# Hybrid attention and MoE block on one core: gate and up biases loaded ahead of the output projection, and TensorE's pairs 3 to 11 as a loop with the pair's number in a register

## The chip, the cores and the metric

The kernel runs on one core of one Trainium2 chip. The metric is the device time of one execution in microseconds; the median of several runs is given. Times inside an execution come from one execution taken by the profiler.

## What is computed

One decoder block on 256 tokens of 1024 channels, all in float32. Cut to what matters:

```
h     = rmsnorm(x, norm1_w);  proj = h @ w_in          # 1024 x 5632, split in nine parts
y_a   = causal attention of 8 heads with rope
y_b   = hgrn2, a gated linear recurrence of 4 heads
mixed = sigmoid(gate_a) * (y_a @ moba_up) + sigmoid(gate_b) * (y_b @ hgrn_up)
x     = x + mixed @ w_out
h2    = rmsnorm(x, norm2_w)
logits = h2 @ router_w + router_b                      # top 4 of 32 experts, softmax over the 4
for each expert e: gu = h2 @ w_gate_up[e] + b_gate_up[e]        # 1024 x 2048
                   y  = (clip(up) + 1) * gate * sigmoid(1.702 gate) @ w_down[e] + b_down[e]
x     = x + sum over a token's experts of weight * y
out   = rmsnorm(x, final_norm_w)
```

Every expert gets some tokens, so the weights of all 32 experts (12 MB each) are read once: 403 MB.

## The kernel before

Five engines run programs of their own, written out by hand, with semaphores between them. The program has two parts.

The first part, up to about 220 us, is the mixer: projections, attention, recurrence, the output projection (`wo0`, `wo1`) and the router. Weights of this part come through three buffers `raw`, in the order of the list `LOADS`, on SP's DMA queue. An exact float32 product is made as three products of a rounded part and a rest ("hi" by ScalarE, "lo" by VectorE). The mixed activations are turned by TensorE in four chunks (`mT0` to `mT3`); ScalarE rounds each into `mix_hi` and VectorE forms the rest in `mix_lo`.

The second part is the mixture of experts. The experts go in 16 pairs, pair `j` holding experts 2j and 2j+1. A pair's weights are 12 slots of 2 MB in the tensor `W`: slots m = 0 to 3 are gate and up of the first expert, 4 to 7 of the second, 8 and 9 down of the first, 10 and 11 of the second. All 12 slots of `W` are taken by one pair, and SP reloads a slot for the next pair when TensorE has used it (`used`, L508 on). Pairs 1 and 2 are loaded slot by slot, later ones two slots in one transfer (`load_unit`, L471), and of the last pair the slots from 4 on singly again (`by_slots`, L435); its last two slots come in five pieces (L540 to L547). The first pair's loads stand between the loads of the first part.

TensorE's order within a pair (`pair`, L1862): gate and up of the first expert (`gate_up`, L1779), with the biases added by two matmuls of `pick` and `bias_parts` (L1798); the weighted sums of the former pair into the accumulators (`combine`, L1750: for each of two token tiles two matmuls, L1753); the turned selectors (`selector_T`, L1881); the turned activations (`act_T`, L1822); gate and up of the second expert; down of the first (`down`, L1839); the second's activations turned; the next pair's tokens gathered by a selection matrix (`gather`, L1733); down of the second. In pair 12 the residual is added as well (L1859). In the last pair the former pair's sums stand within its first gate-up, behind the second slot. TensorE's program is written out for all pairs. After pair 12 it reads the largest number of tokens of an expert and branches: the other branch handles more than 64 tokens and isn't taken here.

VectorE (`pair`, L1276) drains gate and up, limits them and multiplies (`activate`, L1253), builds the selectors `selw` (L1236) and `sel` (L1227), drains turned activations (L1274) and gathered tokens (L1250). ScalarE takes the sigmoid (L845) and drains y (L850, L851). Both run this part as a loop.

The biases of gate and up: ScalarE issues four loads of 128 KB (L830) to `bias_raw`, a page of `M`, after the squares of the second norm, rounds them into `bias_parts` (L833), and VectorE forms the rest (L1296), which sets `bias_ready`. TensorE's first bias matmul waits for it. ScalarE then loads `b_down` (L840). The end: the final weights are loaded into `FW` once `x_free` is set (L559), the accumulators are normed and stored.

The semaphore waits of TensorE on loads are in `arrived` (L1759), the wait of the first bias matmul here:

```
if s == 2:
    if opening:
        pe.wait_ge(bias_ready, 1)
    for half in range(2):
        mm(gu[half][:], pick[:, b]..., bias_parts[:, 512 * half:512 * half + 512], ...)
```

## Time and profile before

| what | us |
|---|---|
| median of 3 runs (lowest, highest) | 1134.02 (1131.09, 1135.79) |
| the profiled run | 1131.64 |
| its span, first instruction to last | 1129.8 |
| TensorE's matmuls busy in the span | 1080.0 (96%) |
| VectorE, ScalarE busy | 348.5 (31%), 223.1 (20%) |
| DMA engines busy with SP's queue | 92.3% of the span |
| TensorE's granted clock, mean | 0.993 of full speed |

A busy TensorE isn't the same as a TensorE that sets the pace: the ends of its matmuls are modelled, and where weights come late its idle time is small beside its work. Which of the two sets the pace is read by stretches: a pair's time, what TensorE waited for in it, and what the DMA moved meanwhile.

### The profile page before, as it was taken

Reading aid. Unit: us, or ns where it says so; the run is one execution under the profiler, and the core shown is the slowest. Engines: PE = TensorE matmul, PEld = TensorE weight load, DVE = VectorE, ACT = ScalarE, POOL = GpSimd, SP = SyncE. Lnnn points to the kernel's source line nnn. Section 1 sums busy time; section 2 is a strip of 40 time slices with the busy share of each in tenths; the row PEclk is TensorE's granted clock in tenths of the full one; section 3 lists DMA queues with packets and bytes.
Section 4 is the critical chain, followed back from the end, with each engine's and each line's share of the span. In section 5 each row is a group of like instructions: output and inputs, shape, how many; then the busy total and the mean of one; then the engine's idle time right before and its main releaser. Section 6 shows DMA issues by size and latency. Waiting matters only on the chain.

```text
span 1129.8 us, 14618 instructions
## 1 busy us (share of the span) xinstructions
PE 1080.0 (96%) x6237; PEld 529.0 (47%) x6237; DVE 348.5 (31%) x686; ACT 223.1 (20%) x354; POOL 47.9 (4%) x38
## 2 busy tenths in 40 slices
PE   7999999999999999999998989898989899999997
PEld 7889888734343434434343424343343434343432
DVE  4994887432213032222222212120303022222112
ACT  6645774211010101010101010100010101010102
POOL 0392000000000000000000000000000000000000
PEclk9999999999999999999999999999999999999999
DMA  9548549899999999999999999999999999999995
GB/s 318 194 150 319 203 164 363 319 413 425 428 429 437 426 431 432 432 429 431 430 430 431 433 429 429 432 434 429 428 434 433 429 428 430 434 430 425 430 423 205
DMA packets 35797, 439.23 MB, mean 389 GB/s; under 512 B 2916, under 2 KB 5752, under 8 KB 20504
## 3 DMA queue, kind: packets, MB, share of 16 engines
q1 hardware_dynamic: 34624, 437.23, 92.3%
q10 hardware_dynamic: 1112, 1.08, 0.3%
q8 instruction: 51, 0.84, 0.3%
q14 instruction: 10, 0.08, 0.0%
HBM read 437.25 MB, written 1.05 MB: 388 GB/s over the span
## 4 chain that ended last, share of the span: by engine, by line
PE 67%; DMA 21%; DVE 2%; another core or an unknown queue 1%; issue 1%; ACT 0%; DVEq 0%; SPq 0%
PE PS L1779 30%; PE PS L1839 15%; DMA W<-in_w_gate_up_dram 13%; DMA W<-in_w_down_dram 8%; PE PS L1733 3%; PE PS L1753 3%; PE PS L1822 2%; PE PS L1440 2%; PE PS L1444 2%; PE PS L1447 2%; PE PS L1798 1%; PE PS L1426 1%; PE PS L1859 1%; DVE w_lo L454 0%
## 5 line engine op out<-in xcount | busy, mean ns | idle before, releaser
L1779 PE MATMUL PS<-W,M 128*64 128x512 f32 x2048 | 462.2, 603 | 24.6 <-DMA W<-in_w_gate_up_dram 15.9
L1779 PEld LDWEIGHTS PS<-W,M 128*64 128x64 f32 x2048 | 146.4, 138 | 310.2 <-issue 281.1
L1839 PE MATMUL PS<-W,M 128*64 128x512 f32 x1024 | 226.4, 594 | 8.3 <-DMA W<-in_w_down_dram 8.2
L1258 DVE TENSOR_SCALAR M<-PS 128x256 f32<-128x256 f32 x64 | 27.2, 425 | 528.2 <-PE PS L1779 528.2
L1839 PEld LDWEIGHTS PS<-W,M 128*64 128x64 f32 x1024 | 74.5, 137 | 146.0 <-issue 144.1
L845 ACT ACTIVATE M<-M 128x256 f32<-128x256 f32 x64 | 26.7, 418 | 489.1 <-DVE M L1258 489.1
L850 ACT COPY M<-PS 64x512 f32<-64x512 f32 x31 | 18.0, 579 | 266.2 <-PE PS L1839 266.2
L1274 DVE COPY M<-PS 128x512 f32<-128x512 f32 x32 | 22.1, 692 | 126.7 <-PE PS L1822 126.7
L1733 PE MATMUL PS<-M,X 128*128 128x128 f32 x480 | 57.6, 278 | 0.0
L1753 PE MATMUL PS<-M,SELT 128*128 128x512 f32 x120 | 55.5, 605 | 0.0
L1733 PEld LDWEIGHTS PS<-M,X 128*128 128x128 f32 x480 | 54.7, 192 | 1.0
L612 POOL TENSOR_SCALAR W<-W,SMALL 128x512 f32<-128x512 f32 x1 | 1.9, 1855 | 1021.8 <-DVE SMALL L1342 1021.8
L1822 PEld LDWEIGHTS PS<-CST,M 64*64 64x64 f32 x1024 | 32.3, 134 | 17.6 <-issue 13.7
L1268 DVE TENSOR_TENSOR M<-M 128x256 f32<-128x256 f32 x64 | 38.6, 603 | 4.9 <-ACT M L845 2.7
L1822 PE MATMUL PS<-CST,M 64*64 64x64 f32 x1024 | 36.7, 221 | 1.3 <-DVE M L1268 1.3
L1753 PEld LDWEIGHTS PS<-M,SELT 128*128 128x128 f32 x120 | 21.6, 189 | 33.7 <-issue 33.7
L454 DVE TENSOR_TENSOR w_lo<-raw,hi_a 128x2048 fp32r<-128x2048 f32 (+1 forms) x16 | 32.6, 2055 | 11.3 <-ACT hi_a L651 11.3
L1250 DVE TENSOR_TENSOR M<-PS,SMALL 128x512 f32<-128x512 f32 x32 | 22.1, 692 | 33.9 <-PE PS L1733 32.6
L1444 PE MATMUL PS<-w_lo,hT_hi 128*128 128x512 f32 x128 | 31.7, 389 | 0.0
L1264 DVE SCALAR_TENSOR_TENSOR M<-M 128x256 f32<-128x256 f32 x64 | 27.2, 425 | 2.2
L651 ACT CAST hi_a<-raw 128x2048 fp32r<-128x2048 f32 (+1 forms) x16 | 26.6, 1696 | 4.4 <-DMA raw<-in_w_in_dram 2.7
L1262 DVE TENSOR_SCALAR M<-PS 128x256 f32<-128x256 f32 x64 | 26.7, 417 | 0.0
(265 smaller groups left out, 840.7 us busy)
## 6 DMA issues: line engine op xcount, KB each, us to landing
W<-in_w_gate_up_dram SPq DMA_DIRECT2D x50, 4096.0 KB, 47.9
W<-in_w_down_dram SPq DMA_DIRECT2D x24, 4096.0 KB, 48.4
W<-in_w_gate_up_dram SPq DMA_DIRECT2D x28, 2048.0 KB, 17.8
W<-in_w_down_dram SPq DMA_DIRECT2D x14, 2048.0 KB, 18.6
raw<-in_w_in_dram SPq DMA_DIRECT2D x10, 2048.0 KB, 8.8
raw<-in_w_out_dram SPq DMA_DIRECT2D x2, 2048.0 KB, 10.6
W<-in_w_down_dram SPq DMA_DIRECT2D x3, 1024.0 KB, 45.9
raw<-in_w_in_dram SPq DMA_DIRECT2D x2, 1024.0 KB, 8.9
```

What stands on the lines that cost most here:

```text
L454: tensor_tensor(raw_part(what, j, lo=True), raw_part(what, j), hi_part(PIECES[n][3]), ALU.subtract).then_inc(lo_ready[PIECES[n][2]], 1)
L845: nc.scalar.activation(sg, gate[b], ACT.Sigmoid, scale=ALPHA).then_inc(sigm_ready, 1)
L1258: v.tensor_scalar(gate[b], g2[:, :, 0], LIMIT, None, ALU.min).then_inc(gate_ready, 1)
L1262: v.tensor_scalar(up[b], g2[:, :, 1], LIMIT, -LIMIT, ALU.min, ALU.max).then_inc(gu_drained, 1)
L1264: v.scalar_tensor_tensor(out=up[b], in0=up[b], scalar=1.0, in1=gate[b], op0=ALU.add, op1=ALU.mult).then_inc(up_ready, 1)
L1268: v.tensor_tensor(act[b].rearrange("p (c q) -> p q c", c=8)[:, 32 * half:32 * half + 32, :], up[b].rearrange("p (q c) -> p q c", c=8), sg. ...
L1444: mm(ps[:], hi[:, k, rows], w_l[:, k], start=False, stop=False)
L1733: ins = mm(dst[:, P * a:P * a + P], hidden(tt, 4 * part + a), sel[:, tt, :], start=(tt == 0), stop=(tt == TT - 1))
L1753: ins = mm(acc[tt][n][:], selT[:, P * tt:P * tt + P], Y[:, 512 * n:512 * n + 512], start=False, stop=True, skip_group_check=True)
L1779: ins = mm(gu[half][64 * g:64 * g + 64, :], hTe[:, k, tok], gu_slot[slot][:, kk, c:c + 512], start=(k == 0), stop=(k == KD - 1))
L1822: ins = mm((gu[1] if b else multi)[rows, cols], act[b][rows, cols], ident[rows, rows], start=True, stop=True)
L1839: ins = mm(dst[64 * n:64 * n + 64, :], actT[b][:, 4 * kh + k, :], dn_slot[slot][:, k, 512 * n:512 * n + 512], start=(kh == 0 and k == 0), ...
```

## The change

Four things are changed.

1. The gate and up biases are loaded by SP instead of ScalarE, ahead of the load of `wo0` and behind a wait for `ya1`; `bias_raw` is another page (one of `W`). ScalarE rounds them between the second and the third mixed chunk, VectorE forms the rest ahead of the last chunk. `mix_lo` is split in two halves in different pages, which makes room. The load of `b_down` no longer waits for `bias_ready`. TensorE's first bias matmul waits for a semaphore `pick_ready` too.
2. TensorE's pairs 3 to 11 are one loop body with the pair's number in a register. Waits whose count hangs on the pair are made with registers. The body has one more turned block (a transpose) ahead of each `act_T`, which the code has for every pair with a number in a register.
3. In the last pair the former pair's sums are split: the first token tile stays within the first gate-up, the second comes behind it. VectorE builds the last pair's `selw` ahead of the activation.
4. All slots of the last pair are loaded singly.

The diff, cut to its core:

```
-        bias_raw = mpage(1)
+        bias_raw = mpage(7)
...
-            return not first_round or j < 3 or j == PAIRS - 1 and m >= 4
+            return not first_round or j < 3 or j == PAIRS - 1
...
+                if what == "wo0":
+                    filled(sp, "ya1")
+                    for x in range(4):
+                        sp.dma_start(bias_raw[E * x:E * x + E, :],
+                                     A["b_gate_up"][0].rearrange("e (g n) -> g e n", g=2)[x % 2]).then_inc(bias_loaded, 16)
...
             for j in range(4):
                 filled(se, f"mT{j}")
-                st.did(nc.scalar.copy(mixed_chunk(mix_hi, j), turned_mix(j)), mix_hi_ready)
+                st.did(nc.scalar.copy(mixed_chunk(j), turned_mix(j)), mix_hi_ready)
+                if j == 1:
+                    se.wait_ge(bias_loaded, 64)
+                    st.did(nc.scalar.copy(bias_parts, bias_raw), bias_hi_ready)
...
-            b_gu = A["b_gate_up"][0].rearrange("e (g n) -> g e n", g=2)
-            for x in range(4):
-                se.dma_start(bias_raw[E * x:E * x + E, :], b_gu[x % 2]).then_inc(bias_loaded, 16)
-            filled(se, "lg1")
-            se.wait_ge(bias_loaded, 64)
-            st.did(nc.scalar.copy(bias_parts, bias_raw), bias_hi_ready)
             se.wait_ge(lgmax_ready, 1)
...
-            se.wait_ge(bias_ready, 1)
             se.dma_start(DN_B, A["b_down"][0]).then_inc(moe_small_loaded, 16)
...
             mixed_lo(2)
+            ve.wait_ge(bias_hi_ready, 1)
+            st.did(v.tensor_tensor(bias_parts[2 * E:4 * E], bias_raw[2 * E:4 * E], bias_parts[2 * E:4 * E], ALU.subtract),
+                   bias_ready)
             mixed_lo(3)
...
             def pair(p, e, last=False):
+                if last:
+                    select_weighted(e)
                 activate(p * 2, 0, 0)
-                select_weighted(e)
                 if not last:
+                    select_weighted(e)
                     select(e + 2)
...
                 if m % 2 == 0:
-                    pe.wait_ge(slot_loaded[m], r * (16 * PAIRS) + 16 * (j + 1))
+                    pe.wait_ge(slot_loaded[m], 16 * (j + 1) if isinstance(r, int) else r * (16 * PAIRS) + 16 * (j + 1))
+                elif not isinstance(j, int):
+                    return slot
...
                 def former_sums(s):
                     if s == 1:
                         pe.wait_ge(y_ready, i + 1)
-                        ins = combine()
-                        if only:
-                            ins.then_inc(x_free, 1)
+                        combine([0])
...
-                    if not final:
-                        pe.wait_ge(y_ready, i + 1)
-                        combine()
+                    pe.wait_ge(y_ready, i + 1)
+                    ins = combine([1] if final else range(TT))
+                    if only:
+                        ins.then_inc(x_free, 1)
...
-            for j in range(PAIRS - 3):
-                pair(0, j, residual=(j == PAIRS - 4))
+            for j in range(3):
+                pair(0, j)
+            with pe.Fori(3, PAIRS - 4) as j:
+                pair(0, j)
+            pair(0, PAIRS - 4, residual=True)
```

Where instructions move, in the order of each engine's program. TensorE at the seam between two middle pairs, before: the last down of a pair (L1839) and the first matmuls of the next pair's gate-up (L1779).

```order
L1839 MATMUL PS<-W,M 64x512 [waits slot_loaded10,y_ready,actT_ready]
L1839 MATMUL PS<-W,M 64x512 x15
L1779 MATMUL PS<-W,M 64x512 [waits gu_drained,slot_loaded0,hTe_ready]
L1779 MATMUL PS<-W,M 64x512
L1779 MATMUL PS<-W,M 64x512 [waits gu_drained]
L1779 MATMUL PS<-W,M 64x512 x13
```

The same engine now, the head of the loop (L1790 is the gate-up matmul, L1930 the loop) and its foot:

```order
L1930 UNCONDITIONAL_BRANCH
L1930 ISA
L1772 ISA [waits hTe_ready]
L1802 ISA [waits slot_loaded0]
L1790 MATMUL PS<-W,M 64x512 [waits gu_drained]
L1790 MATMUL PS<-W,M 64x512
L1802 REGISTER_ALU
L1790 MATMUL PS<-W,M 64x512 [waits gu_drained]
L1790 MATMUL PS<-W,M 64x512 x13
```

```order
L1851 MATMUL PS<-W,M 64x512 [waits slot_loaded10,y_ready,actT_ready]
L1851 MATMUL PS<-W,M 64x512 x15
L1930 REGISTER_ALU
L1930 COMPARE_AND_BRANCH
```

Waits that were part of a matmul have become instructions of their own, and a compare-and-branch stands where the next pair followed.

TensorE in the last pair, before: the former pair's sums (L1753) behind the second slot, and the selectors (L1881) straight behind gate and up.

```order
L1753 MATMUL PS<-M,SELT 128x512 [waits y_ready]
L1753 MATMUL PS<-M,SELT 128x512 x3
L1779 MATMUL PS<-W,M 64x512 [waits slot_loaded2]
L1779 MATMUL PS<-W,M 64x512 x7
L1798 MATMUL PS<-bias_parts,pick 128x512 x2
L1779 MATMUL PS<-W,M 64x512 x8
L1881 MATMUL PS<-CST,M 128x128 [waits selw_ready]
```

And now (L1762 are the sums, L1810 the biases, L1891 the selectors):

```order
L1762 MATMUL PS<-M,SELT 128x512 [waits y_ready]
L1762 MATMUL PS<-M,SELT 128x512
L1790 MATMUL PS<-W,M 64x512 [waits slot_loaded2]
L1790 MATMUL PS<-W,M 64x512 x7
L1810 MATMUL PS<-bias_parts,pick 128x512 x2
L1790 MATMUL PS<-W,M 64x512 [waits slot_loaded3]
L1790 MATMUL PS<-W,M 64x512 x7
L1762 MATMUL PS<-M,SELT 128x512 [waits y_ready]
L1762 MATMUL PS<-M,SELT 128x512
L1891 MATMUL PS<-CST,M 128x128 [waits selw_ready]
```

Two of the four sums have moved behind the last two slots of gate and up.

## Rows read from the trace of the kernel before

**Rows 1.** The page: the span, and GB/s in 40 equal slices.

```profile
span 1129.8 us, 14618 instructions
...
GB/s 318 194 150 319 203 164 363 319 413 425 428 429 437 426 431 432 432 429 431 430 430 431 433 429 429 432 434 429 428 434 433 429 428 430 434 430 425 430 423 205
```

**Rows 2.** Busy time by stretch, each one pair: stretch, length, engines, PEclk, DMA share, GB/s.

```profile
382.46:435.36 52.90, 52.90 (x304) 21.42 (x302) 11.58 (x29) 5.65 (x10) 0.00 (x0) 1.00 1.00 431
656.07:714.30 58.23, 55.25 (x302) 22.36 (x302) 11.58 (x29) 5.59 (x11) 0.00 (x0) 0.97 1.00 431
890.70:956.46 65.76, 60.50 (x311) 23.21 (x311) 11.57 (x29) 7.72 (x13) 0.00 (x0) 1.00 1.00 429
956.46:1009.40 52.94, 52.94 (x295) 22.04 (x297) 11.57 (x29) 3.20 (x7) 0.00 (x0) 0.97 1.01 434
1009.40:1067.09 57.69, 55.23 (x313) 22.13 (x309) 11.56 (x29) 6.02 (x11) 0.00 (x0) 1.00 1.00 430
```

**Rows 3.** The chain that ended last, in pair 14: start, us, what.

```profile
999.52 48.06 DMA W<-in_w_down_dram
1047.72 7.09 PE PS L1839 x32
```

**Rows 4.** Timeline, start and us: branches of TensorE, ScalarE and SP.

```profile
956.46 2.12 PE L1779 MATMUL PS<-W,M 128*64 128x512 f32 x6 [2.68 <-issue]
...
277.29 0.58 ACT L851 COPY M<-PS 64x512 f32<-64x512 f32 x1
277.89 1.28 ACT L845 ACT_TABLE_LOAD   x1
...
1089.75 0.34 SPq L559 DMA_DIRECT2D X<-in_final_norm_w_dram  x1
```

**Rows 5.** Busy time by stretch at the stream's start, columns as in rows 2.

```profile
215.00:220.00 5.00, 4.84 (x38) 4.00 (x37) 3.05 (x16) 0.00 (x0) 0.00 (x0) 1.00 1.05 358
220.00:225.00 5.00, 5.00 (x25) 1.72 (x26) 0.89 (x2) 0.00 (x0) 0.00 (x0) 1.00 1.01 331
```

**Rows 6.** Line 467 from 210.9 to 216 us: ns, starts; issue to landing.

```profile
L467 SPq DMA_DIRECT2D W<-in_w_down_dram x2: 328/380/433, 211.4 to 214.7; - x2
L467 SPq DMA_DIRECT2D W<-in_w_gate_up_dram x1: 328/328/328, 211.0 to 211.0; - x1
...
DMA to landing us min/median/max: 8.6/15.9/18.6
```

**Rows 7.** Timeline: the biases, and the places to which they move.

```profile
185.46 0.59 ACT L801 CAST mix_hi<-PS 128x512 fp32r<-128x512 f32 x1 [3.02 <-PE PS L1590]
...
190.17 0.69 DVE L1140 TENSOR_TENSOR mix_lo<-PS,mix_hi 128x512 fp32r<-128x512 f32 x1 [2.99 <-ACT mix_hi L801]
...
212.82 1.77 ACTq L830 DMA_DIRECT2D M<-in_b_gate_up_dram  x4
...
227.31 1.05 ACT L833 CAST bias_parts<-M 128x1024 fp32r<-128x1024 f32 x1 [14.20 <-DMA M<-in_b_gate_up_dram]
...
228.39 1.22 DVE L1296 TENSOR_TENSOR bias_parts<-M,bias_parts 64x1024 fp32r<-64x1024 f32 x1 [7.45 <-ACT bias_parts L833]
...
230.40 0.74 PE L1798 MATMUL PS<-bias_parts,pick 128*128 128x512 f32 x2
```

**Rows 8.** The last pair: timeline of TensorE, then line 546's last two issues.

```profile
1074.11 3.70 PE L1753 MATMUL PS<-M,SELT 128*128 128x512 f32 x8
...
1086.67 0.44 PE L1881 MATMUL PS<-CST,M 128*128 128x128 f32 x2 [1.03 <-DVE M L1236]
1088.42 1.15 PE L1822 MATMUL PS<-CST,M 64*64 64x64 f32 x32 [1.31 <-DVE M L1268]
...
1108.71 10.52 PE L1839 MATMUL PS<-W,M 128*64 128x512 f32 x48
...
L546 SPq DMA_DIRECT2D W<-in_w_down_dram x2: 4227/4238/4249, 1074.9 to 1079.2; - x2
...
DMA to landing us min/median/max: 36.9/38.4/39.9
```

34 lines of the change are left out of this document (18 added, 16 removed).

## The prediction

> **What bounds the kernel now.** I read the page first: the span is 1129.8 us, and the row of GB/s per slice is uneven up to about 226 us (slices of 28 us; 164 in the sixth) and then stands near 430 until the last slice but one [rows 1]. From there on the transfers of the expert weights fill the DMA engines. Next I read the stretches that hold one pair each [rows 2]. Pair 3 (382.46 to 435.36) takes 52.90 us and TensorE is busy in all of it; this is a pair at TensorE's own speed. Pair 8 (656.07 to 714.30) takes 58.23 us at the same 431 GB/s: here TensorE has eaten the lead that the loads had, and goes at the pace of the DMA. So one pair costs TensorE 52.9 us and the DMA 58.2 us, and between pair 3 and the end TensorE has time to spare.
>
> The chain of waits tells where TensorE is last released by a transfer: the w_down load that ends at 1047.6 us, followed by the matmuls at 1047.72 in pair 14 [rows 3]. From there to the end TensorE runs nearly without a gap, but the transfers are only a little ahead of it. The last piece of weights is issued at 1079.2 and takes 36.9 us, so it lands at 1116.1; the final block of 24 matmuls (48 records) runs from 1108.71 for 10.52 us, so its last two matmuls, which need that piece, start at about 1118.4 [rows 8]. The margin is 2.3 us. The end of this kernel is thus the stream of weights plus a tail in which TensorE and stream are almost level.
>
> **The biases' move.** Before, ScalarE issues four loads of 128 KB at 212.82 and waits for them until 227.31 [rows 7]. They take no time from TensorE: their last step on VectorE ends at 229.61, and TensorE's bias matmuls follow its earlier ones at 230.40 in their turn [rows 7]. What they take is DMA time just where the stream begins: 358 and 331 GB/s with the DMA engines fully busy, against 431 later [rows 2, 5]. Three loads of weights of 2 MB stand in this stretch; from their issue and landing times they land at 219.6 (211.0 + 8.6), 227.3 (211.4 + 15.9) and 233.3 (214.7 + 18.6) [rows 6]. At the steady pace such a load takes a twelfth of 58.23 us, 4.85 us. The steps are 7.7 and 6.0 us: 2.8 and 1.15 us too long. The first step lies wholly under the bias loads, the second after them. From below the saving is the bytes alone, 0.52 MB at 430 GB/s, 1.2 us; from above both excesses, 4.0 us. I take the 2.8 us of the first step, since it is the one that the biases overlap. The stream is never empty later on: at 223.6 it had a load in hand that lands at 233.3, and 2.8 us less of that leaves enough.
>
> Afterwards the loads stand on SP's queue ahead of wo0's load, behind the wait for ya1, at about 156 us, in a slice at 164 GB/s [rows 1]; nothing there is short of DMA time, so I cost them at nothing. If that cover were gone, wo0's load would be later by their 1.2 us. ScalarE's rounding of the bias (1.05 us) now stands between the second and the third mixed chunk, where it idled 3.02 us, and VectorE's difference (1.22 us) ahead of the last chunk, where it idled 2.99 us [rows 7]: nothing either. The small b_down load moves ahead too and stays in the stretch; nothing gained. All of this shifts the stream, and with it TensorE's release at 1047.6, by 2.8 us.
>
> **The last pair.** Before, all four sums of pair 14 (8 records, 3.70 us) stand within the first gate-up, and after it TensorE idles 1.03 us for VectorE's selectors (L1236) and 1.31 us for the activation (L1268) [rows 8]. Now two of the four sums, 1.85 us, fill that hole, and VectorE builds the selectors before it. The activation chain sets off 1.85 us earlier; the two sums and the transposes take 1.85 + 0.44 us, about what the chain needs. So the 2.3 us of idle time go. The margin to the last piece of weights is the same 2.3 us, so all of it just fits: 2.3 us, and from below 1.5 if a piece is later than it was. The first four loads of this pair come one by one now, which lets its first matmuls start no later. The release of x moves behind the sums, to about 1085 us, but SP issues the load of the final weights only at 1089.75 [rows 4], so this costs nothing.
>
> **The loop.** TensorE's pairs 3 to 11 become nine passes of one body. It adds per pass two transposes (two such cost 0.44 us [rows 8], I take 0.4), some nine register instructions and waits of their own, and a branch back over 156 matmuls. Nothing in the trace shows TensorE branching back. The nearest rows: its own jump over the other branch of the If, ahead of pair 13, showed 2.68 us in which it waited for nothing (it contains reading a register from memory); SP's way through the same If, from the end of its last weight issue at 1083.4 to 1089.75, took 6.3 us; ScalarE's small loop goes back in 0.02 us (277.87 to 277.89) [rows 4, 8]. The engine and the kind of code are nearest to the 2.68, so I take 2.7, and keep 0 and 6.3 for the range. For the register instructions there is no row; they are at least nothing, since they are issued while matmuls are queued, and at most a part of the 2.68; I take 0.3. Together 3.4 us a pass, 0.4 to 7.0.
>
> Against this stands TensorE's spare time. Without waits pair 12 would start at 382.46 + 9 x 52.90 = 858.6; it starts at 890.70, 32.1 us later. Pair 13 has none (52.94), pair 14 has 57.69 - 52.9 = 4.8 us, nearly all before 1047.7 [rows 2, 3]; pair 12 I leave out, since it carries the residual sums and the jump. That is 36.9 us, less the 2.8 by which the stream comes earlier, 34.1 us, or 3.8 us a pass. So 3.4 is hidden, narrowly: the cost shows only above 3.8 us a pass, then nine times. The slots come free later as well, but TensorE still frees a pair in 56.3 us where the DMA needs 58.2, and it does so behind a queue that already holds loads; the stream doesn't run dry.
>
> Here a rule of the Trainium skill speaks against the change. "Runtime: NRT & Kernel Launch", Instruction fetch mechanics, says that a taken branch whose target isn't in the small window of prefetched code stalls for a fetch by DMA, and that kernels therefore prefer full unrolling. The trace's 2.68 us agree that a far jump costs microseconds, and the 0.02 of the small loop that a near one doesn't; what a jump back over this body costs no row shows. "Advanced Engine Details and Errata", Control Flow Timing, gives a compare-and-branch about 108 ns; by that alone a pass would cost under 1 us and the sum would be the same, as it is hidden.
>
> **The sum.** 2.8 + 2.3 = 5.1 us off the span: 1124.7 us. The profiled run took 1131.64 us, 1.8 more than its span, but the median of the runs is 1134.02 and the mean of all four 1133.1, 3.3 above the span. I set the forecast by that mean: 1124.7 + 3.3 = 1128.
>
> **Rivals.** (A) The branch back costs more than the spare time. Place: the head of each pass; it decides from 3.8 us a pass. For it: SP's 6.3 us, and that the 2.68 us may be the visible rest of a longer stall, the matmuls in the queue having covered its start. They would cover as much in the loop, though, and the 2.68 include a register's load. Price: at 5 us a pass 9 x 1.2 = 11 us later than the forecast, 1139; at 7.0 us, 29 us, 1157. By the skill's rule of the stalling branch, which has no figure there, this is the case that would follow if a fetch under full DMA load takes as long as on SP. Chance 0.18. (B) The early part gives only the bytes back, 1.2 us or less, because what slowed the loads at 215 to 240 us is something else (the second long step had no bias beside it), and the last pair 1.5 to 2.3 us: 2.7 to 3.5 us in all, 1130. Chance 0.24. (C) The stream gains both excess steps, 4.0, and the tail 2.3: 6.3 us, 1127. It is the upper side of the forecast and not apart in kind. Chance 0.20, with 0.38 for the forecast itself.
>
> **How the numbers follow.** About 0.5%, 5.7 us, is what a measurement of this kernel can tell from no change. The forecast's 5.1 us lies just inside; with the scatter of the runs about two fifths of its 0.38 and nearly all of (C) come out beyond it, 0.35. Slower by over 0.5% is most of (A), 0.16. The rest, 0.49, is no difference that can be told. The range leaves out the dear half of (A) and the edge of (C): 1123 to 1138.
>
> **What would show it.** In the changed kernel's trace the bias matmuls wait for nothing and the weights' landings near 227 and 233 us come 3 to 4 us earlier; the pairs 3 to 11 take 52.9 us plus the pass's cost until the lead is used up, and 58.2 after; a gap ahead of the first gate-up matmul of each pass is the branch. TensorE's release by a transfer in pair 14 lies near 1045; if no transfer releases it in pairs 9 to 14, (A) has come about. In the last pair the idle time ahead of L1881 and L1822 (before's lines) is under 0.5 us. What would prove me wrong: pairs of over 56.7 us from pair 3 on; or landings no earlier than before.

## The result, and the profile after

The changed kernel takes 1123.27 us (median of four runs, 1122.79 to 1123.45) against 1133.86 us for the kernel before on the same chip (1131.09 to 1135.79). The ratio is 0.9903, 95% interval 0.9884 to 0.9922: 10.6 us faster, where 5.1 us off the span and 1128 us were forecast. The profiled spans are 1121.6 and 1129.8 us, 8.2 us apart; nearly all of the other 2.4 us comes from the profiled run of before, which at 1131.64 us lies 2.2 us under the median here.

The page of the changed kernel: span, GB/s in 40 slices, and the DMA queues (packets, MB, share of 16 engines). Queue q8 brings TensorE's own instructions.

```profile
span 1121.6 us, 14718 instructions
...
GB/s 312 203 152 303 223 156 394 316 427 428 428 427 435 430 432 429 431 430 431 432 431 430 436 431 435 431 431 430 430 430 432 432 429 434 430 430 430 424 426 250
...
q8 instruction: 32, 0.52, 0.2%
```

On the page of before the same line reads:

```profile
q8 instruction: 51, 0.84, 0.3%
```

So 19 packets of 16 KB are missing. The prediction has no term for this line, and it turns out to hold a third of the result.

Busy time by stretch, changed kernel, columns as in [rows 2]: two stretches at the stream's start, then pairs 2, 3, 7 and 13.

```profile
215.00:220.00 5.00, 4.84 (x38) 4.11 (x38) 2.89 (x17) 0.72 (x3) 0.00 (x0) 1.00 1.02 436
220.00:225.00 5.00, 5.00 (x28) 2.03 (x28) 2.07 (x7) 0.00 (x0) 0.00 (x0) 1.00 1.01 390
330.13:383.03 52.90, 52.90 (x304) 21.42 (x302) 11.58 (x29) 5.64 (x10) 0.00 (x0) 1.00 1.02 435
383.03:436.38 53.35, 53.35 (x307) 21.69 (x304) 11.59 (x29) 5.64 (x10) 0.00 (x0) 1.00 1.00 430
596.39:654.70 58.31, 57.02 (x320) 23.00 (x318) 11.57 (x29) 8.08 (x13) 0.00 (x0) 1.00 1.00 432
952.56:1008.57 56.01, 56.01 (x304) 22.59 (x306) 11.57 (x29) 3.20 (x7) 0.00 (x0) 0.95 1.00 430
```

Pair 3, the loop's first pass, takes 53.35 us against 52.90 us for the written-out pair 2: 0.45 us for the body's extra transposes and everything else in it. At the stream's start the rates are 436 and 390 GB/s, where they were 358 and 331 [rows 5].

The issues of weights there (ns, starts) and their time from issue to landing, changed kernel:

```profile
L473 SPq DMA_DIRECT2D W<-in_w_down_dram x2: 328/380/433, 211.9 to 215.3; - x2
L473 SPq DMA_DIRECT2D W<-in_w_gate_up_dram x1: 328/328/328, 211.6 to 211.6; - x1
...
DMA to landing us min/median/max: 7.2/12.4/14.1
```

They land at 218.8 (211.6 + 7.2), 224.3 (211.9 + 12.4) and 229.4 us (215.3 + 14.1); before it was 219.6, 227.3 and 233.3 [rows 6]. The steps are now 5.5 and 5.1 us instead of 7.7 and 6.0. The third load lands 3.9 us earlier.

The chain that ended last, changed kernel (start, us, what): the last place at which a transfer releases TensorE is no longer in pair 14 [rows 3] but in pair 12, at 894.08.

```profile
845.31 48.73 DMA W<-in_w_gate_up_dram
894.08 5.06 PE PS L1790 x16
...
1042.74 6.87 PE PS L1851 x32
...
1061.47 6.87 PE PS L1790 x32
```

(The residual sums stand in this chain too, in pair 12, as 7.16 us from 908.32.) Event by event, before and after: TensorE's release by the third gate-up load of pair 12, 900.37 and 894.08 (6.3 us earlier); the first down of pair 14, 1047.72 and 1042.74 (5.0); the start of pair 15, 1067.09 and 1061.47 (5.6); the end of the kernel, 1129.8 and 1121.6 (8.2). The last pair thus adds 2.6 us. Its timeline on TensorE, changed kernel:

```profile
1078.01 1.98 PE L1762 MATMUL PS<-M,SELT 128*128 128x512 f32 x4
1079.83 0.38 PE L1891 MATMUL PS<-CST,M 128*128 128x128 f32 x2
1080.14 1.15 PE L1834 MATMUL PS<-CST,M 64*64 64x64 f32 x32
...
1100.43 10.60 PE L1851 MATMUL PS<-W,M 128*64 128x512 f32 x48
```

No bracket with idle time stands behind these rows: the waits of 1.03 and 1.31 us [rows 8] are gone. The last issues of w_down, changed kernel:

```profile
L557 SPq DMA_DIRECT2D W<-in_w_down_dram x5: 3299/4240/4242, 1058.1 to 1074.3; - x5
...
DMA to landing us min/median/max: 35.6/41.6/44.3
```

The last piece is issued at 1074.3 and lands after 35.6 us, at 1109.9. The final block starts 8.28 us earlier than in [rows 8], so its last two matmuls start at about 1118.4 - 8.3 = 1110.1. The margin of 2.3 us has shrunk to 0.2: TensorE and stream end level.

### The profile page after: what moved, and what is told of

Same layout as the page of the kernel before. It is cut to its first block, busy times and chain, and to the rows that moved or that the text cites. A ratio compares the mean times of both kernels' runs of the same rounds, so it can differ in the third digit from the quotient of the medians.

```text
span 1121.6 us, 14718 instructions
## 1 busy us (share of the span) xinstructions
PE 1087.0 (97%) x6255; PEld 529.9 (47%) x6255; DVE 348.6 (31%) x686; ACT 222.7 (20%) x354; POOL 47.8 (4%) x38
## 4 chain that ended last, share of the span: by engine, by line
PE 68%; DMA 22%; DVE 2%; issue 1%; ACT 0%; DVEq 0%; SPq 0%
PE PS L1790 31%; DMA W<-in_w_gate_up_dram 22%; PE PS L1851 14%; PE PS L1742 3%; PE PS L1762 3%; PE PS L1834 2%; PE PS L1449 2%; PE PS L1453 2%; PE PS L1456 2%; PE PS L1810 2%; PE PS L1435 1%; PE PS L1871 1%; DVE w_lo L460 0%; PE PS L1864 0%; PE PS L1702 0%
## 5 line engine op out<-in xcount | busy, mean ns | idle before, releaser
L1790 PE MATMUL PS<-W,M 128*64 128x512 f32 x2048 | 465.8, 607 | 19.2 <-DMA W<-in_w_gate_up_dram 13.7
L1790 PEld LDWEIGHTS PS<-W,M 128*64 128x64 f32 x2048 | 145.1, 139 | 309.7 <-issue 288.4
L1762 PE MATMUL PS<-M,SELT 128*128 128x512 f32 x120 | 55.8, 606 | 0.0
L1742 PEld LDWEIGHTS PS<-M,X 128*128 128x128 f32 x480 | 54.7, 192 | 1.0
L1762 PEld LDWEIGHTS PS<-M,SELT 128*128 128x128 f32 x120 | 21.5, 189 | 34.0 <-issue 34.0
```

Source lines behind the costliest of these rows:

```text
L1742: ins = mm(dst[:, P * a:P * a + P], hidden(tt, 4 * part + a), sel[:, tt, :], start=(tt == 0), stop=(tt == TT - 1))
L1762: ins = mm(acc[tt][n][:], selT[:, P * tt:P * tt + P], Y[:, 512 * n:512 * n + 512], start=False, stop=True, skip_group_check=True)
L1790: ins = mm(gu[half][64 * g:64 * g + 64, :], hTe[:, k, tok], gu_slot[slot][:, kk, c:c + 512], start=(k == 0), stop=(k == KD - 1))
```

## The experiments

Times are medians, ratios to the kernel before on the same chip with their 95% intervals. All kernels are made from the changed one or from the one before, and "releases" means the starts of TensorE's third gate-up slot in pairs 7 to 12, where it waits about 2.5 us for a transfer in nearly all kernels. The spans come from one execution each.

| kernel | us | ratio (interval) | q8 packets | span us |
|---|---|---|---|---|
| unrolled | 1126.1 | 0.9943 (0.9929 to 0.9956) | 51 | 1123.9 |
| bias_only | 1129.17 | 0.9966 (0.9952 to 0.9979) | 51 | 1127.4 |
| last_only | 1130.0 | 0.9978 (0.9969 to 0.9987) | 51 | 1127.7 |
| loop_only | 1129.18 | 0.9968 (0.9956 to 0.998) | 32 | 1128.7 |
| after_again | 1122.85 | 0.9913 (0.9899 to 0.9926) | 32 | 1121.3 |
| body4 | 1127.84 | 0.9952 (0.9939 to 0.9966) | 54 | 1126.0 |
| body3 | 1127.63 | 0.9954 (0.9941 to 0.9968) | 57 | 1125.2 |
| no_singly | 1123.24 | 0.9913 (0.9898 to 0.9929) | 32 | 1122.6 |
| half_loop | 1124.75 | 0.9932 (0.9919 to 0.9946) | 41 | 1122.7 |
| biases_again | 1127.13 | 0.9952 (0.9938 to 0.9966) | 32 | 1125.4 |
| bytes_again | 1125.05 | 0.9932 (0.9918 to 0.9945) | 32 | 1123.3 |
| residual_early | 1123.29 | 0.9919 (0.9906 to 0.9933) | 30 | 1121.0 |
| body2 | 1124.4 | 0.9933 (0.992 to 0.9947) | 37 | 1122.3 |
| packets15 | 1123.5 | 0.9926 (0.9912 to 0.9939) | 32 | 1121.7 |
| packets30 | 1123.59 | 0.9928 (0.9914 to 0.9941) | 32 | 1121.8 |
| pool_code | 1143.62 | 1.0096 (1.0081 to 1.0112) | 32 | 1141.4 |
| pool_half | 1130.56 | 0.998 (0.9971 to 0.9989) | 32 | 1128.8 |
| five_out | 1126.01 | 0.995 (0.9934 to 0.9967) | 44 | 1123.9 |

### The parts one by one

**unrolled** is the changed kernel with pairs 3 to 11 written out.

```
-            with pe.Fori(3, PAIRS - 4) as j:
-                pair(0, j)
-            pair(0, PAIRS - 4, residual=True)
+            for j in range(PAIRS - 3):
+                pair(0, j, residual=(j == PAIRS - 4))
```

> The changed kernel with TensorE's pairs 3 to 11 written out again; biases and last pair as changed. Theory S (the stream's early start and the last pair are all of the 10.6 us): as the changed kernel, within 1 us, so 10 to 11 us faster than before; pairs 3 to 5 take 52.9 instead of 53.3 us. Theory L (the loop gives a part, since its code isn't loaded again in each pass: 0.52 MB of instructions moved instead of 0.84 MB): 1 to 3 us slower than the changed kernel, 7.5 to 9.5 us faster than before, with 0.84 MB of instructions in its trace and the releases by transfers in pairs 8 to 12 later by as much.

**bias_only** is the kernel before with the first of the four edits alone.

```
-        bias_raw = mpage(1)
+        bias_raw = mpage(7)
...
+                if what == "wo0":
+                    filled(sp, "ya1")
+                    for x in range(4):
+                        sp.dma_start(bias_raw[E * x:E * x + E, :],
+                                     A["b_gate_up"][0].rearrange("e (g n) -> g e n", g=2)[x % 2]).then_inc(bias_loaded, 16)
...
-            for x in range(4):
-                se.dma_start(bias_raw[E * x:E * x + E, :], b_gu[x % 2]).then_inc(bias_loaded, 16)
```

> The kernel before with the moved biases alone. Theory S: the stream lands 3.4 to 4 us earlier from 227 us on, and as the tail follows it, the kernel is 3.5 to 5 us faster than before. Theory B (only the bytes count): 1.2 us faster. In both the last pair keeps its two waits of 1.0 and 1.3 us.

**last_only** is the kernel before with the third and the fourth, the last pair's sums, selectors and single slots.

```
-                        ins = combine()
-                        if only:
-                            ins.then_inc(x_free, 1)
+                        combine([0])
...
+                    ins = combine([1] if final else range(TT))
```

> The kernel before with the split sums, VectorE's selectors ahead and the last pair loaded singly, no more. Both theories: the hole of 2.3 us ahead of the turned activations goes, but the last piece of weights lands at 1116.1 us as before, so the gain is 2.2 to 3.2 us. If the margin to the last piece were narrower than I read it, under 1.5 us.

**loop_only** is the kernel before with the loop.

```
-            for j in range(PAIRS - 3):
-                pair(0, j, residual=(j == PAIRS - 4))
+            for j in range(3):
+                pair(0, j)
+            with pe.Fori(3, PAIRS - 4) as j:
+                pair(0, j)
+            pair(0, PAIRS - 4, residual=True)
```

> The kernel before with the loop of nine passes alone. Theory S: no difference, within 0.5 us, and 0.44 us more per pass until the lead is used up. Theory L: 1 to 3 us faster, 0.52 MB of instructions moved. Were the branch back dear, a gap would stand ahead of the first gate-up matmul of each pass; in the changed kernel's trace there is none.

Measured: the loop alone makes the kernel 0.32% faster, the biases 0.34%, the last pair 0.22%. Their sum is 0.88%, and the whole change has 0.97 and, in a second set of runs, 0.87%. The parts add up, and the loop, which I had at no gain, is as large as either of the others. Without the loop the other parts make 0.57% (unrolled), 6.5 us: the forecast's 5.1 us was a little low for these parts, and half of the whole because it had nothing for the loop. The span of loop_only is only 1.1 us shorter than that of before; its profiled run, at 1130.47 us, is the slowest of six. Its release in pair 12 is 2.75 us earlier, at 897.62 against 900.37.

The trace of last_only shows why this part stops at 2.35 us (1132.35 - 1130.0; by the ratio it is 2.5 us). TensorE's timeline, its rows with idle time in the last block:

```profile
1101.18 3.65 PE L1841 MATMUL PS<-W,M 128*64 128x512 f32 x16 [0.19 <-DMA W<-in_w_down_dram]
1113.39 3.65 PE L1841 MATMUL PS<-W,M 128*64 128x512 f32 x16 [0.29 <-DMA W<-in_w_down_dram]
```

With the stream where it was, the hole of 2.34 us vanishes, and the pieces of w_down become what TensorE waits for: the margin of 2.3 us was eaten exactly, as the prediction said.

In bias_only the releases stand at 603.31 and 896.34 where before has 607.44 and 900.37: 4.1 and 4.0 us earlier, while the kernel's time is 3.2 us shorter and its last pair still has both waits:

```profile
1082.64 0.44 PE L1889 MATMUL PS<-CST,M 128*128 128x128 f32 x2 [1.04 <-DVE M L1246]
1084.39 1.41 PE L1830 MATMUL PS<-CST,M 64*64 64x64 f32 x32 [1.31 <-DVE M L1278]
```

### The branch back, and bodies of other sizes

The foot of the loop's first pass and the head of the second, TensorE's timeline of the changed kernel:

```profile
429.29 7.09 PE L1851 MATMUL PS<-W,M 128*64 128x512 f32 x32
436.21 10.47 PE L1790 MATMUL PS<-W,M 128*64 128x512 f32 x48
```

7.09 us from 429.29 ends at 436.38, behind the start of the next row (the ends are modelled). There is no gap. The branch back costs nothing that can be seen. The kernels with two, three and four pairs in a body ask where that ends.

```
-            with pe.Fori(3, PAIRS - 4) as j:
-                pair(0, j)
+            with pe.Fori(3, PAIRS - 4, 3) as j:
+                for s in range(3):
+                    pair(0, j + s)
```

**body3** is this one. **body4** and **body2** step by four and by two, with pair 11 written out behind the loop.

> The changed kernel with three pairs in the body, three passes: some 1900 instructions, 120 KB. Theory L: if that is kept, 0.60 to 0.65 MB of instructions and 0.5 to 1 us slower than the changed kernel; if not, 0.84 MB and 2 to 3 us slower. Theory R: as the changed kernel.

> The changed kernel with four pairs in the loop's body: two passes over pairs 3 to 10, pair 11 written out. Theory L (it is the instructions not loaded again that give the gain): four pairs are some 2500 instructions, 160 KB; if that is more than TensorE keeps, all is loaded as if written out, 0.84 MB, and the kernel is 2 to 3 us slower than the changed one, as the unrolled one. If the body is still kept, one body less is loaded four times: 0.68 MB and 1 to 1.5 us slower. Theory R (what helps is that waits are instructions of their own, or the transposes, whatever is loaded): as the changed kernel. A gap ahead of pair 7 would show what a branch back to code that isn't kept costs.

> The changed kernel with two pairs in the body, four passes over pairs 3 to 10, pair 11 written out: some 1260 instructions, 80 KB. If TensorE keeps the body, as it does with one pair: four bodies in the loads instead of two, some 37 packets, and 0.5 to 1.2 us slower than the changed kernel, no gap at a branch back. If it doesn't keep it, as with three and four pairs: over 50 packets, gaps of 2 to 3 us ahead of pairs 5, 7 and 9, and 4 to 5 us slower.

TensorE's idle time at the seam, body3 ahead of pair 6:

```profile
545.52 12.22 PE L1790 MATMUL PS<-W,M 128*64 128x512 f32 x48 [3.15 <-issue]
```

and body4 ahead of pair 7:

```profile
598.53 4.93 PE L1790 MATMUL PS<-W,M 128*64 128x512 f32 x21 [2.27 <-issue]
```

The branch back over three or four pairs costs 2.3 to 3.2 us of idle time, and in body3 the first gate-up runs slower behind it (12.22 us instead of 10.3 to 10.5), its first 10.45 us at a mean granted clock of 0.84. That is the price I had taken from the If's jump, 2.7 us. Over one pair or two it costs nothing: body2 has no such gap. These stalls fall where TensorE has time to spare, so they aren't what makes the kernels slower: in body3 the release in pair 12 is 3.9 us later than in after_again (897.59 against 893.73), and so is the end. The count of packets tells the two cases apart: 51 with all written out, 32 with a body of one pair, 37 with one of two, but 57 and 54 with bodies of three and four. A body of one or two pairs is loaded once and kept, one of three is loaded anew in every pass. From 440 to 922 us the changed kernel's queues (packets, MB, share) read

```profile
q1 hardware_dynamic: 7112, 207.13, 100.3%
q8 instruction: 1, 0.02, 0.0%
```

and those of before, from 440 to 960 us,

```profile
q1 hardware_dynamic: 7674, 223.61, 100.0%
q8 instruction: 22, 0.36, 0.3%
```

A pair is loaded with some 2.5 packets of 16 KB (22 in 520 us, pairs of 58.3 us), about 40 KB. So 80 KB of code are kept and 120 KB are not. Where between them the bound lies was not tried.

### Where the loop's gain comes from

**half_loop** keeps pairs 3 to 7 as a loop and writes 8 to 11 out.

```
-            with pe.Fori(3, PAIRS - 4) as j:
-                pair(0, j)
+            with pe.Fori(3, 8) as j:
+                pair(0, j)
+            for j in range(8, PAIRS - 4):
+                pair(0, j)
```

> The changed kernel with pairs 3 to 7 as the loop (five passes) and 8 to 11 written out. Theory L (each packet of instructions that isn't loaded gives some 0.18 us, 3.4 us for the 19 packets between the unrolled and the changed kernel): four of eight bodies are loaded again, 41 to 42 packets, so 1.5 to 2 us slower than the changed kernel. Theory T (the gain hangs on the late pairs, where TensorE waits for transfers): the whole 3.4 us lost, since the loop covers only the early pairs.

It lies between the two, with 41 packets, at 0.9932. Its releases, TensorE's timeline:

```profile
777.02 5.08 PE L1790 MATMUL PS<-W,M 128*64 128x512 f32 x16 [2.58 <-DMA W<-in_w_gate_up_dram]
...
836.86 3.65 PE L1790 MATMUL PS<-W,M 128*64 128x512 f32 x16 [0.90 <-DMA W<-in_w_gate_up_dram]
...
895.14 5.35 PE L1790 MATMUL PS<-W,M 128*64 128x512 f32 x16 [2.58 <-DMA W<-in_w_gate_up_dram]
```

With the one before, at 718.74, the steps are 58.28, 59.84 and 58.28 us: the stream does not lose a little in each pair that brings code, it loses 1.5 us once. The kernels with all pairs written out have the same thing (before: 782.39 to 842.10, 59.71 us; unrolled: 778.26 to 837.98, 59.72), and so have body3 (twice) and body4. With the packets that queue q8 had brought by each release (the queue's count from 0 to that time) a pattern appears:

| kernel | step of 59.7 to 59.8 us | q8 packets by its start and end |
|---|---|---|
| half_loop | 777.02 to 836.86 | 26, 28 |
| before | 782.39 to 842.10 | 35, 38 |
| unrolled | 778.26 to 837.98 | 35, 38 |
| bias_only | 778.27 to 838.05 | 35, 38 |
| last_only | 781.99 to 841.80 | 35, 38 |
| body4 | 720.55 to 780.21 | 35, 38 |
| body3 | 661.46 to 721.20 | 33, 38 |
| body3 | 837.84 to 897.59 | 43, 46 |

In the kernels that had 28 packets before the release in pair 7 (before, unrolled) the releases are already 1.2 to 1.3 us late (pair 7: before 607.44, loop_only 606.16; pair 8: unrolled 661.61, half_loop 660.46). The steps fit the 28th, 36th and 44th packet, eight apart, wherever in time they fall. That gives a forecast which the last kernel was made for: with pairs 7 to 11 written out, the 28th goes a pair earlier.

```
-            with pe.Fori(3, PAIRS - 4) as j:
-                pair(0, j)
+            with pe.Fori(3, 7) as j:
+                pair(0, j)
+            for j in range(7, PAIRS - 4):
+                pair(0, j)
```

> Pairs 3 to 6 as the loop, pairs 7 to 11 written out; all else as in the changed kernel. What is asked is how TensorE's code packets (16 KB each) cost the stream its time. Over the earlier runs TensorE's release by the third gate-up load of a pair is 58.3 us after the last one, but for single steps of about 59.8, and these stand where 28, 36 or 44 packets have gone, wherever in time that is: with pairs 8 to 11 written out (28 packets by 836.9) at 836.86. Theory 'stair' (every eighth packet costs about 1.4 us, those between nothing): here the 28th packet goes a pair earlier, at about 770 us, so the releases are 660.5, 718.7, then 778.5 (the step), 836.8, 895.1; 43 packets in all, the 36th behind 895 and no 44th, so the time is that of the kernel with pairs 8 to 11 written out, ratio 0.993. Theory 'a price for each packet' (0.18 us): the releases drift by 0.4 us a pair from pair 7 on, 777.4, 836.1, 894.8, with no step of 1 us, ratio 0.9935. Theory 'something at that place in the stream or in pair 11': the step stays between 777 and 836.9.

TensorE's releases in **five_out**:

```profile
660.19 5.35 PE L1790 MATMUL PS<-W,M 128*64 128x512 f32 x16 [2.58 <-DMA W<-in_w_gate_up_dram]
...
718.46 5.31 PE L1790 MATMUL PS<-W,M 128*64 128x512 f32 x16 [2.57 <-DMA W<-in_w_gate_up_dram]
...
778.28 3.65 PE L1790 MATMUL PS<-W,M 128*64 128x512 f32 x16 [0.88 <-DMA W<-in_w_gate_up_dram]
...
836.58 5.35 PE L1790 MATMUL PS<-W,M 128*64 128x512 f32 x16 [2.59 <-DMA W<-in_w_gate_up_dram]
...
894.85 5.35 PE L1790 MATMUL PS<-W,M 128*64 128x512 f32 x16 [2.58 <-DMA W<-in_w_gate_up_dram]
```

The steps are 58.27, 59.82, 58.30 and 58.27 us, and the step is where the stair put it, a pair earlier than in half_loop, with 26 packets by 718.46 and 28 by 778.28. Each release lies about 0.3 us or less from what was written down; a price for each packet and a fault of the place are both out. The time came out at 0.995 instead of 0.993, the span at 1123.9 us against 1122.7 us; the intervals of the two kernels overlap. The expectation had 43 packets and no 44th, but the trace has 44, and the 44th stands behind 1106 us, among the last pieces of weights. TensorE waits 1.87 us for such a piece at 1109.66, where half_loop, with 41 packets, waits 0.33 us at 1108.44. That is the further 1.2 us: one more step, at the very end.

The steps behind pair 12 can be seen as well, in the kernels that a transfer of w_down releases in pair 14. From the release in pair 12 to this one it is 147.3 us in before, unrolled and body4 (the 44th packet lies between), in five_out (the 36th), and in no_singly and body2 (the 28th): 147.30 to 147.36 us. In residual_early (below), where the count only goes from 21 to 26, it is 146.00 us.

For the whole kernel the stair gives this: the changed one ends with 32 packets, the one before with 51, so it has the step at 28 alone, late, and those at 36 and 44 fall away, 2 x 1.45 = 2.9 us. Measured are 3.2 us for loop_only and, by medians from different chips, 2.8 to 3.3 us for the changed kernel (1123.27 and 1122.85) against unrolled (1126.1).

The kept traces show how the steps come about. Each load of weights reports its landing in 16 parts. The first part to land stays on a beat of 9.71 us (the time of one load of 4 MB) through every step; what moves is a single part with each packet of code. Half_loop, loads in order, with the times of the last eight parts behind the first:

| first part lands | q8 packets so far | last eight parts, us behind the first |
|---|---|---|
| 637.55 | 21 | 1.49, 1.53, 1.60, 1.64, 1.75, 1.77, 3.34, 3.43 |
| 705.53 | 23 | 1.63, 1.65, 1.75, 1.80, 3.04, 3.10, 3.35, 3.44 |
| 773.52 | 26 | 1.71, 3.01, 3.08, 3.14, 3.17, 3.33, 3.36, 3.45 |
| 812.37 | 27 | 3.01, 3.08, 3.14, 3.18, 3.27, 3.34, 3.37, 3.45 |
| 822.08 | 28 | 3.01, 3.08, 3.14, 3.18, 3.27, 3.33, 3.36, 5.00 |
| 890.06 | 31 | 3.15, 3.20, 3.28, 3.34, 4.55, 4.67, 4.91, 5.03 |

The first eight parts lie within 0.75 us all the time. Each packet makes one of the other eight later by about 1.5 us, a different one each time, and it stays late. While the lap isn't full, the last part of a load doesn't move, and neither does TensorE. The 28th packet falls on a part that is already the latest, and the whole load is complete 1.55 us later. In the changed kernel, with no packet from 440 to 910 us, the sixteen times hardly move (the last part stays 3.4 to 3.6 us behind the first).

### Is it code as such, or any small packet?

**packets15** and **packets30** take the changed kernel and let ScalarE issue one or two copies of 16 KB in each of its fifteen pairs, from one DRAM tensor to another.

```
             with se.Fori(0, E // 2 - 1) as p:
                 pair(p)
+                for x in range(2):
+                    se.dma_start(out[0, bass.ds(p * 8 + 4 * x, 4), :].rearrange("(o a) n -> o (a n)", o=1),
+                                 A["w_out"][0, 4 * x:4 * x + 4, :].rearrange("(o a) n -> o (a n)", o=1)).then_inc(packets_done, 16)
```

> The changed kernel in which ScalarE also copies 16 KB from one place of DRAM to another in each of its fifteen passes (into rows of the output that are written over at the end). Theory L1 (packets of that size that ride on single DMA engines are what the written-out code costs, and the loop saves them): 15 of them cost about as much as 15 packets of instructions, 2 to 3 us. Theory L2 (the written-out code costs in another way, the packets are only its sign): 0.57 us for bytes at 430 GB/s, at most 1 us.

> The same with two such copies a pass, thirty in all. Theory L1: 4 to 6 us slower than the changed kernel, twice the former. Theory L2: 1.1 us, at most 2.

They didn't test what they were made for, packets as large as those of code. The queue of these copies in packets30, which brings 920 packets in the changed kernel:

```profile
q10 hardware_dynamic: 1880, 1.05, 0.3%
```

960 more packets for 30 copies are 32 each, small ones. Twice the copies change nothing (1123.5 and 1123.59 us on the same chip), and against the changed kernel the medians are 0.2 to 0.7 us longer; by the ratios, which carry the scatter of the kernel before, it is 1.5 to 2.8 us. The release in pair 12 stands at 894.00 in packets30 and at 894.08 in the changed kernel. The same bytes as in 15 more packets of code, cut small, thus cost the stream nothing that can be seen. The bytes alone are not what counts.

**pool_code** and **pool_half** add code on another engine: GpSimd writes zeros of 32 x 1 into an unused corner, 324 and 156 writes beside each of fifteen pairs, written out.

```
+            for q in range(PAIRS - 1):
+                pool.wait_ge(sel_ready, q + 1)
+                for x in range(27):
+                    for c in range(3):
+                        for r0 in range(0, P, 32):
+                            ins = nc.gpsimd.memset(SMALL[r0:r0 + 32, 29 + c:30 + c], 0.0)
+                    st.did(ins)
+                    st.settle()
```

> The changed kernel in which GpSimd, idle in the experts' part, writes zeros into three unused columns, 324 small writes beside each of fifteen pairs, written out: some 4900 more instructions, 0.31 MB, about the 19 packets that TensorE's loop saves. Nothing waits for them. Theory L1 (packets of instructions among the weights cost time, whoever's they are, because each rides on one DMA engine): 2.5 to 4 us slower than the changed kernel, with the transfers that release TensorE in pairs 7 to 12 later by as much. Theory L2 (TensorE's loop helps in another way, for instance by TensorE not waiting for its own code): within 1 us of the changed kernel.

> The same with 156 writes beside each pair, about 9 packets. Theory L1: 1 to 2 us slower than the changed kernel. Theory L2: within 0.5 us of it.

GpSimd's code comes by q14, with 10 packets in the changed kernel and 29 in pool_half; in pool_code:

```profile
q14 instruction: 48, 0.39, 0.1%
```

38 packets of 8 KB make the kernel some 20 us slower (1143.62 against 1122.85 to 1123.6), and 19 make it 7 us slower. The releases of pool_code:

```profile
552.58 5.21 PE L1798 MATMUL PS<-W,M 128*64 128x512 f32 x16 [2.56 <-DMA W<-in_w_gate_up_dram]
...
792.33 3.65 PE L1798 MATMUL PS<-W,M 128*64 128x512 f32 x16 [2.56 <-DMA W<-in_w_gate_up_dram]
```

Four pairs take 239.75 us, so one takes 59.94 us on average instead of 58.3. TensorE waits for transfers as before, so it is the stream that is slower, and by 1.6 us a pair for 2.5 packets. This is dearer than TensorE's code by far (by the kernel's time 0.5 us a packet against 0.17 for the 19 of unrolled), and no stair. Pair by pair it follows the count of q14 packets:

| kernel | q14 packets between two releases | time between them, us | over 58.29 us |
|---|---|---|---|
| pool_half | 1 | 58.94, 58.95, 58.97 | 0.65 to 0.68 |
| pool_half | 2 | 59.60 | 1.31 |
| pool_code | 2 | 59.59, 59.61 | 1.30 to 1.32 |
| pool_code | 3 | 60.26, 60.27, 60.28 | 1.97 to 1.99 |

Each packet costs 0.65 us. GpSimd makes the same number of writes in every pair, and 156 and 324 writes with two packets each cost the same, so it is the packets and not the writes. The landing parts tell why there is no stair: in pool_half one part of the 16 goes from 6.91 to 8.88 us behind the first over three packets, and the other fifteen stay. These packets fall on the same part every time. A kernel with the same writes in a loop wasn't run. Code written out for one engine thus slows the weights of another.

### The biases' price

**biases_again** loads the biases a second time at their old place, by ScalarE, into an unused page, and lets the load of `b_down` wait for them. **bytes_again** puts one load of the same size there, 128 rows of 4 KB.

```
+            for x in range(4):
+                se.dma_start(mpage(1)[E * x:E * x + E, :],
+                             A["b_gate_up"][0].rearrange("e (g n) -> g e n", g=2)[x % 2]).then_inc(again_loaded, 16)
...
+            se.wait_ge(again_loaded, 64)
```

```
+            se.dma_start(mpage(1), A["w_in"][0][0:P, 0:1024]).then_inc(again_loaded, 16)
...
+            se.wait_ge(again_loaded, 16)
```

> The changed kernel in which the biases are loaded a second time, into an unused page, by ScalarE at the place where the kernel before loads them; b_down waits for them. Costs what the move brought. Theory S: the landing steps near 227 us grow as before, 3 to 4 us, and the kernel is 3 us slower than the changed one. Theory B (bytes alone): 1.2 us slower.

> The same with one load of 128 rows of 4 KB from w_in, as many bytes as the biases but over all 128 partitions, instead of four loads to 32 partitions each. Theory P (what costs over the bytes is that the four loads go to 32 partitions each, and so to few engines at a time): 1.2 us slower than the changed kernel. Theory Q (any transfer of a second queue among the first loads of the stream costs so): 3 us slower, as with the biases.

Both put the same 0.52 MB in the same place. The one load costs 2.1 us over after_again by ratio, the four of 32 rows 4.4 us. The stretch from 215 to 225 us, biases_again:

```profile
215.00:220.00 5.00, 4.85 (x37) 4.12 (x37) 3.15 (x16) 1.90 (x4) 0.00 (x0) 1.00 1.07 374
220.00:225.00 5.00, 5.00 (x27) 1.74 (x27) 1.75 (x7) 0.00 (x0) 0.00 (x0) 1.00 0.97 316
```

and bytes_again:

```profile
215.00:220.00 5.00, 4.85 (x37) 4.12 (x37) 2.89 (x17) 0.76 (x4) 0.00 (x0) 1.00 0.99 421
220.00:225.00 5.00, 5.00 (x27) 2.00 (x28) 2.03 (x7) 0.00 (x0) 0.00 (x0) 1.00 1.04 441
```

The rate falls with the biases as in [rows 5], and hardly with the single load. So the price is not of the bytes (1.2 us at 430 GB/s) but of their form; what in the form it is, the four loads instead of one or the 32 rows of each, wasn't separated.

### Rest of the change, and a try beyond it

**no_singly** gives the last pair's first four slots back as two loads of two.

```
-            return not first_round or j < 3 or j == PAIRS - 1
+            return not first_round or j < 3 or j == PAIRS - 1 and m >= 4
```

> The changed kernel with the last pair's first four slots loaded two by two again. The stream moves the same bytes at the same time; only TensorE's start on the last pair could be later, by the 0.4 us that it idled there before. If the 3.2 us of the last pair's part of the gain hang on single slots, 2 us slower; I expect 0 to 0.6 us slower.

**after_again** is the changed kernel a second time.

> The changed kernel once more, on the chip of the next three. Theory L (the loop gives about 3 us on top of the 6.2 of biases and last pair): 9 to 10.6 us faster than before. If the loop's 3.2 us and the others' overlap: 7 to 8 us.

The two agree (0.9913 both): the single slots are worth nothing that can be told. **residual_early** sets the residual sums in pair 2, so that pair 12 can be the loop's tenth pass.

```
             for j in range(3):
-                pair(0, j)
-            with pe.Fori(3, PAIRS - 4) as j:
+                pair(0, j, residual=(j == 2))
+            with pe.Fori(3, PAIRS - 3) as j:
                 pair(0, j)
-            pair(0, PAIRS - 4, residual=True)
```

> The changed kernel with the residual added in pair 2 instead of 12, and pair 12 in the loop (ten passes). TensorE saves 7.2 us where it is late and pays them where it has a lead; two or three packets of instructions less. Theory: TensorE is then released by transfers again in pairs 12 to 15, and the last piece of weights, which lands within 0.5 us of its use in the changed kernel, bounds the gain: 0.4 to 1 us faster than the changed kernel. If TensorE alone set the end of the changed kernel, up to 5 us.

It is no faster (0.9919), though the residual sums, 7.16 us in the chain of the changed kernel's pair 12, now stand where TensorE has time to spare. Its timeline tells why, in pair 14 and the last block:

```profile
1010.08 3.65 PE L1790 MATMUL PS<-W,M 128*64 128x512 f32 x16 [2.27 <-DMA W<-in_w_gate_up_dram]
1039.32 7.09 PE L1851 MATMUL PS<-W,M 128*64 128x512 f32 x32 [1.71 <-DMA W<-in_w_down_dram]
...
1094.39 3.65 PE L1851 MATMUL PS<-W,M 128*64 128x512 f32 x16 [1.33 <-DMA W<-in_w_down_dram]
...
1106.66 3.65 PE L1851 MATMUL PS<-W,M 128*64 128x512 f32 x16 [0.35 <-DMA W<-in_w_down_dram]
```

What TensorE gains, it waits for transfers: these four waits and one of 1.52 us at 922.54 are 7.2 us, as long as the residual sums. The changed kernel stands where stream and TensorE meet, and no kernel here beat it.

## Why the prediction was right or wrong

**What bounds the kernel** held. Pairs at the DMA's pace take 58.3 us, TensorE's own time is 52.9, and an earlier stream shows one to one at the releases (bias_only: third load 3.9 us and releases 4.0 us earlier). One stretch was read wrongly: 1009.40 isn't the end of pair 13. In the timeline of before, TensorE is in the last down of pair 13 until 1011.2, so pair 13 took 54.7 us and pair 14 55.9; pair 13 had eaten 1.8 us of the spare time, and 3.6 us a pass were free and not 3.8. The term of 3.4 would still have fitted. A release in pair 14 near 1045 didn't come: in the changed kernel no transfer releases TensorE there.

**The biases** were mis-sized. I took the first long step's excess, 2.8 us, "since it is the one that the biases overlap", and left the second's 1.15 us out. Most of both went: the steps are 5.5 and 5.1 us, of the excess of 4.0 us 0.9 is left. With the first landing, 0.8 us earlier, which the prediction didn't count, the third load lands 3.9 us earlier, and TensorE's releases in bias_only are 4.0 us earlier. The upper end of my bound, and rival (C), was thus about the true value for the stream; 3.2 us of it reach the kernel's time. The excess should have been read up to the third landing: 13.7 us for the two steps before, 10.6 us now. That the step under the bias loads alone carried their cost was wrong. Rival (B), the bytes alone, is refuted: by biases_again the price is 4.4 us.

**The last pair** was right in mechanism and size: 2.3 forecast, 2.35 in last_only, 2.6 in the changed kernel's trace. Both waits went, the margin was eaten, and the release of x stayed off the path.

**The loop's term** is where the forecast failed, and it failed in two ways. First, the price of a pass: 3.4 us from the If's jump, measured 0.45. The transposes were right (0.4) and the branch back was nothing. By the packet counts the branch back goes to code that TensorE holds; the If's jump, 3.66 us here, fits code that isn't loaded yet, though its wait also has the reading of a register in it. The nearest row was a row of another case. Body3 and body4, which load their code anew, show 3.15 and 2.27 us: the number was about right for a body that isn't kept. The spare time that was to hide 3.8 us a pass was not needed, and rival (A) fell.

Second, and this moved the result: the sum had no place for a gain. I priced what the loop adds to TensorE's program and not what it takes from the DMA engines. With the stream as the bound, that is a term of the sum like any other. This is the step that failed: a gain put at nothing without a reason, where loop_only measured 3.2 us. It was there to be read: 51 packets of instructions on the page of before, 22 of them between 440 and 960 us, in the very stretch where I had written that the DMA engines are full. As bytes they are 0.3 MB and 0.8 us, and I would have taken it for small; the stair makes them 2.9 us.

So 2.8 + 2.3 + 0 became about 3.2 + 2.4 + 3.2, in all 8.8 us of kernel time in the parts' own runs. Measured for the whole are 10.6 and 10.3 us; the medians of the kernel before lie between 1131.5 and 1133.9 us from chip to chip, so that a difference of 1.5 us is within the scatter. The chances followed the sum: nearly half stood on no difference that can be told, a third on faster. That 1123.27 us still lies in the range of 1123 to 1138 is luck: its low end took in (C) but nothing for the loop.

The rule that the Trainium skill gives, "Runtime: NRT & Kernel Launch", Instruction fetch mechanics, that a taken branch out of the prefetched window stalls for a fetch and that kernels therefore prefer full unrolling, isn't borne out for a body of one pair and of two: branching back over some 40 and 80 KB, more than the two pages of 16 KB at which that section puts the window, shows no stall, and the written-out kernel is the slower one. The measurement decides. Bodies of three and four pairs agree with the rule: they stall. The other, "Advanced Engine Details and Errata", Control Flow Timing, with about 108 ns for a compare-and-branch, is compatible with the 0.45 us a pass, most of which are the transposes; no row shows the branch by itself.

## What to carry to other kernels

Where transfers set the pace, read the instruction queues of the page as a part of the stream: a loop whose body TensorE keeps (here up to two pairs, some 80 KB) is free and takes that traffic away, while a body that is too long brings both the traffic and a stall of 2 to 3 us a pass. Price a jump by whether its target is already loaded, not by the nearest jump in the trace. And put small loads of few rows ahead of the stream, since beside it the four of this case cost 3.2 to 4.4 us where their bytes are 1.2.

## What the hardware showed that I had not expected

TensorE's code cost the stream its time in a stair: pairs of 58.3 us, and one of about 59.75 for every eighth packet of 16 KB (the 28th, the 36th, the 44th), eight steps in seven kernels and a ninth where it was forecast. The landing parts show the mechanism: a packet delays one part in sixteen of the loads, the parts hit go round in a lap of eight, and a load is complete only with its latest part. So seven packets in eight cost nothing and one costs about 1.5 us. GpSimd's packets, half as large, fall on one and the same part, and each costs 0.65 us. That a part is the share of one of the 16 DMA engines suggests itself, and so does the time that a packet of TensorE's code takes, about 1 us (51 packets, 0.3% of 16 engines over 1129.8 us, is 54 us); but the trace doesn't tell the engine of a packet, and why the delay of 1.5 us is longer than the packet stays open, as it does for GpSimd's (48 packets, 0.1% of 16 engines over 1141.4 us, is about 0.4 us each).

TensorE's granted clock after the If's jump: in the changed kernel the first 48 gate-up records of pair 13 take 13.40 us, against 12.22 us in before and 10.30 us in pair 14. The mean granted clock is 0.76 over the first 12.42 us of them and 1.00 in pair 14. Stretches of both, columns as above:

```profile
952.56:964.98 12.42, 12.42 (x46) 4.23 (x48) 0.00 (x0) 0.00 (x0) 0.00 (x0) 0.76 0.99 426
1008.57:1018.87 10.30, 10.30 (x49) 3.24 (x45) 0.00 (x0) 2.44 (x3) 0.00 (x0) 1.00 0.99 422
```

So for part of this stretch, right behind the 3.66 us in which TensorE idled, the lower of its two levels (1.2 GHz) was granted. Pair 13 takes 56.01 us for it where it took 54.7. It costs the kernel little that could be got back here, since the last pieces of weights are only 0.2 us ahead of TensorE; residual_early, which spares TensorE 7.2 us, is no faster.
